# Moving the turned activations 64 bytes against the weight slots in SBUF, in a four-layer transformer kernel

## The edit

`hT` gets 16 float32 elements (64 bytes) in front that nothing uses. What is allocated behind it, `arena`, `parts`, `work` and the rest, moves by as much; the ring, `x`, `w_high` and `w_low` stay where they were. No instruction is added or removed.

```diff
 SLOT = 1024
+LINE = 16
 TAIL = 4
...
         w_high = [sb(f"w_high{i}", SLOT, F32R) for i in range(SPLIT)]
         w_low = [sb(f"w_low{i}", SLOT, F32R) for i in range(SPLIT)]
 
-        hT = sb("hT", 2 * KC * SEQ, F32R)[:, :].rearrange("p (a k n) -> p a k n", a=2, k=KC)
+        hT = sb("hT", LINE + 2 * KC * SEQ, F32R)[:, LINE:].rearrange("p (a k n) -> p a k n", a=2, k=KC)
```

## The program it belongs to

```python
SEQ, D_MODEL, D_FF = 256, 1024, 2816

def swiglu(h, w_gate_up, w_down):
    gu = h @ w_gate_up
    return (jax.nn.silu(gu[..., :D_FF]) * gu[..., D_FF:]) @ w_down

def first_block(x, ...):
    for i in range(2):
        h = rms_norm(x, norm_mix[i])
        x = x + (gdn_mixer(h, ...) if i == 0 else mla_mixer(h, ...))
        x = x + swiglu(rms_norm(x, norm_ffn[i]), ffn_w_gate_up[i], ffn_w_down[i])
    return rms_norm(x, final_norm)
# the second block: diff_attention and swa_sink_attention in the place of the mixers, swiglu_2 behind each
```

## Where the time went without the edit

| | |
|---|---|
| median of 3 runs | 1379.1 us (1376.3 to 1380.39) |
| span of the profiled execution | 1371.8 us |
| TensorE matmul busy | 1339.3 us, 98%, 7229 matmuls |
| TensorE weight load busy | 1135.7 us, 83% |
| VectorE, ScalarE, GpSimd busy | 891.0 us, 710.5 us, 193.4 us |
| share of the chain that ended last | PE 70%, POOL 11%, DVE 9%, DMA 4% |
| matmuls of 256 columns in the lines of `mm3` | 888 (256 and 40 in each of three lines) |
| HBM traffic | 164 GB/s over the span |

### Its profile

The page is one execution under the profiler, slowest core; times in us unless marked ns, Lnnn a source line. Parts: engine busy times, 40 slices in busy tenths (PEclk is TensorE's granted clock), DMA queues, the critical chain, the costliest instruction groups (busy, mean ns, idle before and its releaser), DMA issues.

```text
span 1371.8 us, 18975 instructions
## 1 busy us (share of the span) xinstructions
PE 1339.3 (98%) x7229; PEld 1135.7 (83%) x7229; DVE 891.0 (65%) x1539; ACT 710.5 (52%) x1209; POOL 193.4 (14%) x342
## 2 busy tenths in 40 slices
PE   9999998899999999999999999999999999999998
PEld 8899897778888888888888887888888877888887
DVE  6886887567555467475554699875554587755553
ACT  7765464335444356464443566654443566544441
POOL 2386888500200000000000000000000000000000
PEclk9999999999999999999999999999999999999999
DMA  9666655436555546265555455065555431565552
GB/s 263 192 157 159 141 167 161 108 124 200 185 185 190 181 139 196 78 185 185 186 190 189 139 191 173 23 214 184 184 184 194 159 123 62 170 199 185 187 191 82
DMA packets 172163, 226.46 MB, mean 165 GB/s; under 512 B 11832, under 2 KB 137594, under 8 KB 172074
## 3 DMA queue, kind: packets, MB, share of 16 engines
q1 hardware_dynamic: 166976, 213.03, 48.8%
q0 software_dynamic: 3328, 10.24, 3.5%
q10 hardware_dynamic: 1770, 1.99, 0.5%
HBM read 219.77 MB, written 5.45 MB: 164 GB/s over the span
## 4 chain that ended last, share of the span: by engine, by line
PE 70%; POOL 11%; DVE 9%; DMA 4%; issue 3%; ACT 2%; SPq 0%; POOLq 0%; DVEq 0%; ACTq 0%
PE psum L961 21%; PE psum L963 21%; PE psum L962 21%; POOL vectors L3285 5%; POOL vectors L3288 4%; DVE w_low L708 2%; DMA ring<-in_gdn_w_in 2%; PE psum L1435 1%; PE psum L1395 1%; PE psum L1468 1%; PE psum L952 1%; DVE work L880 1%; PE psum L1194 1%; DMA consts<-keys_scratch 1%; PE psum L1454 1%
## 5 line engine op out<-in xcount | busy, mean ns | idle before, releaser
L708 DVE TENSOR_TENSOR w_low<-ring,w_high 128x1024 fp32r<-128x1024 f32 (+3 forms) x395 | 476.6, 1217 | 320.1 <-ACT w_high L694 319.6
L694 ACT ACTIVATE w_high<-ring 128x1024 fp32r<-128x1024 f32 (+3 forms) x395 | 410.7, 1048 | 423.8 <-PE psum L963 405.5
L961 PE MATMUL psum<-w_high,hT 128*128 128x512 f32 (+2 forms) x944 | 371.2, 393 | 0.0
L963 PE MATMUL psum<-w_high,hT 128*128 128x512 f32 (+2 forms) x944 | 366.1, 388 | 0.0
L962 PE MATMUL psum<-w_low,hT 128*128 128x512 f32 (+2 forms) x944 | 365.5, 387 | 0.0
L961 PE MATMUL psum<-w_high,parts 128*128 128x512 f32 (+1 forms) x532 | 209.6, 394 | 1.1 <-DVE parts L2751 1.1
L963 PEld LDWEIGHTS psum<-w_high,hT 128*128 128x128 f32 x944 | 177.2, 188 | 36.5
L963 PE MATMUL psum<-w_high,parts 128*128 128x512 f32 (+1 forms) x532 | 206.7, 389 | 0.0
L962 PE MATMUL psum<-w_low,parts 128*128 128x512 f32 (+1 forms) x532 | 206.6, 388 | 0.0
L962 PEld LDWEIGHTS psum<-w_low,hT 128*128 128x128 f32 x944 | 177.5, 188 | 33.8
L961 PEld LDWEIGHTS psum<-w_high,hT 128*128 128x128 f32 x944 | 177.4, 188 | 33.7
(11 more groups left out here) (308 smaller groups left out, 1410.8 us busy)
## 6 DMA issues: line engine op xcount, KB each, us to landing
ring<-in_ffn_w_gate_up SPq DMA_DIRECT2D x176, 256.0 KB, 3.1
ring<-in_w_gate_up SPq DMA_DIRECT2D x176, 256.0 KB, 3.1
ring<-in_gdn_w_in SPq DMA_DIRECT2D x48, 512.0 KB, 5.5
ring<-in_ffn_w_down SPq DMA_DIRECT2D x44, 512.0 KB, 3.2
ring<-in_w_down SPq DMA_DIRECT2D x44, 512.0 KB, 3.2
ring<-in_da_w_qkv SPq DMA_DIRECT2D x24, 512.0 KB, 3.9
ring<-in_gdn_w_out SPq DMA_DIRECT2D x16, 512.0 KB, 3.8
ring<-in_mla_w_out SPq DMA_DIRECT2D x8, 512.0 KB, 4.1
```

Of the source, the lines that this page charges most:

```text
L694: nc.scalar.activation(piece_slot(w_high, n), piece_slot(ring, n), ACT.Copy).then_inc(s.w_hi, 1)
L708: nc.vector.tensor_tensor(piece_slot(w_low, n), piece_slot(ring, n), piece_slot(w_high, n).bitcast(F32), ALU.subtract).then_inc(s.w_lo, 1)
L961: mm(out, lhs[0], rhs[0], start=start, stop=False)
L963: return mm(out, lhs[1], rhs[0], start=False, stop=stop)
```

## On the chip

Slower: a run takes 1.5% more time than it did.

The kernel with the change took 1395.1 us (median of 4 runs, 1394.2 to 1396.7) against 1377.7 us of the kernel before in the same comparison: a ratio of 1.0148, with a 95% interval of 1.012 to 1.0175. It is slower, by 16.5 to 24 us. The forecast was 1368 us.

The account below looks back on a forecast made before the run. The prediction took TensorE's matmul stream as the bound: 5,184 x 2.2 ns = 11 us saved, nothing coming back elsewhere, so 1379.1 - 11 = 1368 us. Its range was 1346 to 1388 us, 8 times in 10.

Parts of the forecast that it names:

- TensorE sets the time: Whole kernel: TensorE busy for 98% of the span, nearly all a dense stream of 4,296 matmuls of 512 columns.
- the 14 ns: 512-column matmuls: 227 ns a step against 213 ns of columns; the change can act only through this remainder.
- the forecast gain: 256-column matmuls: 2.2 ns less each, from 13.3 to 11.1 ns beside the columns.
- the sign and size of the effect for 512 columns: All 4,296 and 888 matmuls on the path: each gains 2.2 ns, 11 us together.
- the direct sample: Latents' 512-column matmuls, already 64 bytes off: 234 ns, 7 ns over the aligned ones; given less weight, though not none.
- the strongest way to a loss: Every 512-column matmul takes 234 ns: 4,296 x 7 ns = 30 us, 1409 us; slower by over 0.3% had 0.22.

## Looking back

### Why the prediction was wrong

**The main cause.** In the 4,296 matmuls of 512 columns the turned activations (in the SBUF regions `hT` and `parts`) are the stationary operand, and the weights are streamed from their slots. The change put the activations 64 bytes off the slots, modulo 256 (24 of these matmuls, whose operand already lay 64 bytes off, went to 128), and at that distance a matmul takes 233.3 ns from start to start instead of 227.2 to 227.5. That is 25.4 us more; 768 matmuls of 256 columns, in which the activations stream and the weights are stationary, gave 1.3 us back (119.6 to 117.8 ns). The span grew by 23.0 us, and the time by a ratio of 1.0148 (1.012 to 1.0175). With ring, slots and activations all moved by 64 bytes together, the kernel was as fast as before (0.9995, 0.9973 to 1.0017); with `hT` alone moved, only the matmuls with `hT` slowed down (233.3 ns, against 227.4 with `parts`). So the distance of the two operands of a matmul sets the loss, and neither the place of one of them nor what the other engines do.

The steps add up to 24 us, the ratio of the times to 20 us; the difference lies inside the interval, and nothing else was found to account for it.

**What held.** The forecast said that TensorE sets the time, that the change could act only through the 14 ns that each 512-column matmul takes beside its 213 ns of columns, and that these could depend on where the weight load and the moving operand meet in SBUF. The first two held: the 14 ns became 20 ns, and the span grew by about what the steps lost. Of the third, the runs show that the step depends on the distance of the two operands, not that it is the two reads that meet. For the 768 matmuls of 256 columns in which `hT` streams, the forecast gain was right in sign and nearly in size: 1.7 ns for 2.2.

**The step that failed: the sign and size of the effect for 512 columns.** It was taken from the 256-column matmuls of the latents (the compressed queries and keys of the latent attention, in `parts`), which already lay 64 bytes off and ran at 118 instead of 120 ns, and 2.2 ns were put on all 5,184 matmuls of 512 and 256 columns, for 11 us. (The two steps differ by 2.0 ns, which would be 10 us. And 120 of the 5,184 were those of the latents themselves, which the change moved on from 64 to 128 bytes: they went from 116.4 to 118.8 ns.) The trace of before also held the direct sample, 512-column matmuls with latents as the stationary operand at plus 64 bytes, 24 of them: 234 ns against 227. It was set aside because those matmuls read the weights in four pieces. It was the right sample. This table has the mean steps by distance of the turned activations from the weight slots, modulo 256; those of the latents' matmuls stand in the column of their own distance, since the latents lie 64 bytes further off than `parts`:

| | 0 | 64 | 128 | 192 |
|---|---|---|---|---|
| 512 columns, `hT` stationary | 227.5 | 233.3 | 232.5 | 229.1 |
| 512 columns in four pieces, latents stationary | 228.5 | 233.3 | 231.8 | 229.3 |
| 256 columns, `hT` moving, weights stationary | 119.6 | 117.8 | 119.0 | 115.4 |
| 256 columns, latents moving, weights stationary | 119.8 | 116.4 | 118.8 | 114.6 |
| 256 columns, latents stationary, weights moving | 119.4 | 116.2 | 118.7 | 115.5 |

(In the rows with `hT` the four columns are the kernel before, the change, 128 bytes in front of `hT`, and the slots moved by 64 bytes. In the rows of the latents they are the slots moved, before, the change, and 128 bytes in front. The rows of the latents rest on few steps: 21, 114 and 33 in each kernel.) The four pieces make a difference of 1 ns or less, the distance one of 5 to 6. And the two widths have their best distance in different places: 512 columns at 0, 256 columns at 192. The last two rows show that this goes with the width and not with the roles: with the activations stationary or moving, 256 columns have the same order and nearly the same steps. So a gain at one width says nothing of the other, and the sample to trust was the one of the right width.

**The other side, as it was forecast.** The forecast named this very mechanism as the strongest way to a loss, 4,296 x 7 ns = 30 us and 1409 us. The effect was right and its term too large: 5.9 ns on average instead of 7, and 1.3 us were given back by the 256-column matmuls. It was given a chance of 0.22 and left outside the range. With 4,296 of the matmuls in question at 512 columns, the rows on 512 columns should have carried the sum and the rows on 256 columns a correction of a few microseconds.

**On the notes.** The Trainium skill, in "TensorE: Matmul & The Clock Gate", section "Step-by-step: what each phase is for", states that TensorE has two independent read ports of SBUF and that loading the next weights takes no read bandwidth from the running matmul. The traces agree that the two overlap (the load starts with the matmul and takes 0.19 us of 0.23). But that the running matmul is untouched by where the other operand lies does not fit them: moving the stationary operand by 64 bytes, with all else at its old place modulo 512, makes the step 5.8 ns longer. By the same page, section "Back-to-back issue gap", an isolated step of 512 columns would be about 216 ns, an estimate from its formula, and a stream of loads and matmuls, which this is, about 131 ns; here no mean step at any distance tried comes below 227.

**What stays open.** Why the distance matters was not shown: whether it is a conflict of the two reads in a bank or a line of SBUF, and why the sign matters, can't be read from these traces. Nor was it shown why the order of the distances changes with the width. Only distances that are multiples of 64 bytes were tried. Nor was it tried whether the 14 ns at the best distance would go away with another pattern of the weight load.

### What to carry to other kernels

Where TensorE runs a dense stream, the distance in SBUF between the stationary and the moving operand can be worth 2.5% per matmul, as here: try a multiple of 256 bytes first for streams of 512 float32r columns, and check the step from start to start, in the trace, after any change that shifts an allocation. When a trace offers a natural trial of a change, take the sample whose shape is that of most of the work, and don't carry a nanosecond effect over from another shape. Before a difference of a few microseconds is read from two times, compare the mean granted clock of their runs: here runs of one kernel at 0.986 to 0.990 and at 0.993 to 0.996 lay 5 us apart. A small gap or tensor laid in front of a region moves all regions behind it; pad it to 256 bytes if they should keep their distances.

### What the runs showed of the hardware that was not expected

- The step of a 512-column float32r matmul depends on the distance between its operands modulo 256 bytes: 227.5, 233.3, 232.5 and 229.1 ns at 0, 64, 128 and 192 bytes, all at the full granted clock; moving the pair together by 64 bytes changed nothing (227.5 ns again).
- With 256 columns and the roles exchanged, the order is another: 119.6, 117.8, 119.0 and 115.4 ns. It is the same order with 256 columns and the activations stationary (119.4, 116.2, 118.7 and 115.5 ns, 33 steps each), so it goes with the width. The best of the first four is 8.7 ns over its 106.7 ns of columns, the best of 512 columns 14 ns over its 213.3.
- At the same distance the three matmuls of a product (high by high, high by remainder, remainder by high) need not be slowed alike: with the slots moved by 64 bytes their mean durations were 399, 389 and 393 ns, and before the change 395, 389 and 390 ns in the same order.
